# An encoder layer on eight cores: the own block's last four outputs in pairs, and weight and bias loads placed in tokens that are no longer used

## The chip, the cores and the metric

The kernel runs as one program on the 8 cores of one Trainium2 chip. Each core computes 128 of the 1024 tokens and streams all weights for itself; the cores do not exchange anything. The metric is the device time of the slowest core in microseconds, lower is better.

## The reference, cut to what matters

One layer of a hybrid encoder (sequence 1024, width 1024, float32). Three token mixers share one projection of the normalised input; two of them are bidirectional chunked linear attentions (HGRN2 with 4 heads of key width 128, GLA with 4 heads of key width 64, value width 128), the third is a 2-D neighbourhood attention with 8 heads of width 64 and a bias per head.

```python
h = rmsnorm(x, norm1_w) * (1 + scale1) + shift1
p = h @ w_in                                  # q, k, v, forget gates, output gates, merge gates
o_na  = neighborhood_attention(na_q, na_k, na_v, na_rpb)
o_gla = gla_branch(gla_q, gla_k, gla_v, gla_g, ...)     # o = o_intra + q_dec @ state, forward and backward
o_hg  = hgrn2_branch(hg_q, hg_f, hg_i, hg_g, ...)
merged = g_na*(o_na@w_proj_na) + g_gla*(o_gla@w_proj_gla) + g_hg*(o_hg@w_proj_hgrn)
x = x + gate1 * (merged @ w_out)
h = rmsnorm(x, norm2_w) * (1 + scale2) + shift2
x = x + gate2 * ((silu(h @ w_ffn_gate) * (h @ w_ffn_up)) @ w_ffn_down)
return rmsnorm(x, final_norm_w)
```

## The kernel before

**Data.** The core's own 128 tokens are block `OWN` = 3 of 8 blocks. `HS` holds the normalised input of all 8 blocks, transposed: 16 rows of 1024 columns (rows 0 to 7 the high part, 8 to 15 the low part of each float), 64 KB a partition. Values and keys of all blocks are needed only up to piece `P_GV1` (the last GLA value piece); after it the neighbourhood attention's keys and values (`P_NK`, `P_NV`) read blocks 1 to 5 alone, and after `LAST_HS` (= `P_NV[1]`) only the own block is read.

**Pieces.** The work is a fixed list of 79 pieces, w0 to w78, each with one load of weights of up to 1 MB (128 partitions of 2048 floats). The ones that matter here: w10 `P_GV1`; w11, w12 `P_HQ` and w13 `P_GQ` (queries); w14, w15 `P_NK`; w16, w17 `P_NV`; w18, w19 `P_NQ`; w20 to w23 `P_G` (output gates); w24 to w35 `P_GATE` (merge gates); w36 to w41 `P_PR` (branch projections); w42 to w45 `P_OUT`; w46 to w67 `P_UP`; w68 to w78 `P_DN`. Each core runs them in this order on each engine; no engine reorders.

**One piece.** SyncE issues the load into a buffer `RAW`, ScalarE copies it to its high part `HI` (`high_part`, L942), VectorE subtracts to get the low part `LO` in the buffer itself (`low_part`, L544), and TensorE makes three products of high and low parts per term (`split_product`, L601). A few pieces (`RAW_ONLY`) are used in plain float32.

**Buffers.** `RAW` has 4 ring buffers from the start. Ten more are opened when some other tile is no longer needed (`JOINS`): two named spread lie in the unused blocks of `HS` (8 rows of 256 columns, so a load into one has 1 KB runs instead of 8 KB) and open after `LAST_HS`; further pairs open after the outputs of the own block (keys), after the attention (na), and later. `STREAM` is the order of the loads. A loop at module level gives each load the buffer that came free first, and SyncE then waits, in that one order, for the piece that used the buffer before. The 8 biases of the attention (`BIAS`, 320 KB each) are issued two at a time ahead of w21 to w24, after `LAST_HS`; the wait for the gate rows (`gt_ready`, L511) stands ahead of w26.

**The own block.** `outputs()` runs once, in w17's last unit (`OA_AT`). For each of 8 heads it sums three products in `PM`: the scores `A` by the own values `VO` (L760), and the decayed queries `QD` by the states `SS` in two directions (L761, L762). A float32 product takes two instructions here. Heads 0 to 3 use all 128 rows of the array. Heads 4 to 7 are GLA heads of width 64 (`HEADS`): their two `QD` products use rows 0 to 63 (heads 4 and 6) or rows 64 to 127 (heads 5 and 7), the `A` product all 128. `PLACE` puts head 4 and head 6 in the first half of `PM`, heads 5 and 7 in the second. The level scores (`gram`, L748) have the same heads, rows and halves, one product each. After the outputs come w18 to w20, then the attention: ten pieces, w20 to w29 (`attend`), each with one head's scores (L775) and one head's transposed probabilities (L718).

Of the kernel before, what the change touches and what calls it, by code (L numbers as in the profile page):

```python
# [9 lines left out]
ACT = mybir.ActivationFunctionType  # L10
ALU = mybir.AluOpType

NCORES = 8
P = 128
D = 1024
T = 1024
KD = D // P
HALF = 512
COLS = 2048
RING = 4  # L20
RAWS = RING + 10
SPREAD = (RING, RING + 1)
# [73 lines left out]
def ring_no(p, u):  # L96
# [19 lines left out]
JOINS = [("spread", LAST_HS, P_GATE[-1]), ("keys", P_NV[1], NP), ("na", P_G[0] + 9, P_PR[-1]), ("bias", P_GATE[-1], NP),  # L116
         ("gates", P_PR[-1], NP)]
ROOM_OF = {RING + 2 * n + j: name for n, (name, _, _) in enumerate(JOINS) for j in range(2)}
UNTIL = {RING + 2 * n + j: until for n, (_, _, until) in enumerate(JOINS) for j in range(2)}

SLOT, BEFORE, NTH_LOAD = {}, {}, {}
# [5 lines left out]
_free += [(JOINS[(k - RING) // 2][1] + 1, k) for k in range(RING, RAWS)]  # L127
for _e in STREAM:
    _free = [f for f in _free if _e[0] != "w" or _e[1] <= UNTIL.get(f[1], NP)]
    _free.sort(key=lambda f: f[0])  # L130
    _at, _k = _free.pop(0)
    if _e[0] == "w":
        _from = max(_from, int(_at) if _at < 2 else math.ceil(_at))
    SLOT[_e], BEFORE[_e] = _k, _last.get(_k)
    _last[_k] = _e
    _loads[_k] += 1
    NTH_LOAD[_e] = _loads[_k]
    if _e[0] == "w":

# [27 lines left out]


# [57 lines left out]
def build(nc, cvec, prm, cst, xt, xo, stream, lup, bias, nfin, nwb, out):  # L226
    ctx = ExitStack()
    with ctx:
# [90 lines left out]
        raw_place = [raw_at + k * COLS * 4 for k in range(RING)] + [chunk(0), chunk(7) + NAT * 4]  # L319
# [104 lines left out]
        PAIRS = [at(f"PAIR{j}", chunk(15) if j == 7 else chunk(j) + 1024, [P, 2, 256]) for j in range(8)]  # L424
        GATES, GG = PAIRS[0:6], PAIRS[6:8]
        BIAS = [at(f"BIAS{h}", chunk(8 + h) if h < 7 else ss_at, [P, NAT]) for h in range(8)]
# [33 lines left out]
        def _(sp):  # L460
# [3 lines left out]
            for s, e in enumerate(STREAM):  # L464
# [30 lines left out]
                if e == ("w", P_G[1]):  # L495

                    sp.wait_ge(unit_done, UNITS_TO[LAST_HS])
# [86 lines left out]
        def _(pe):  # L584
# [167 lines left out]
            def outputs():  # L752
# [174 lines left out]
        def _(act):  # L927
# [223 lines left out]
            for p in range(NP):  # L1151
# [61 lines left out]
                if p == NA_AT + NA_STEPS - 1:  # L1213

                    act.wait_ge(og_ready, 1)
                    for j in range(2):
                        own(act, F(GG[j][:, :, :], GG[j][:, :, :], ACT.Sigmoid), sigg_ready)
                    for j in range(GATES_RAW // 2):
                        own(act, F(GATES[j][:, :, :], GATES[j][:, :, :], ACT.Sigmoid), sigm_ready)
# [48 lines left out]
        def _(dve):  # L1268
# [225 lines left out]
            def head_gates(ready, n, semaphore):  # L1494
                dve.wait_ge(ready, n)
                for j in range(2):
                    o = O[:, 4 * j:4 * j + 4, :].rearrange("p (a c) b -> p a (c b)", c=2)
                    ins = tt(o, o, GG[j][:, :, :], ALU.mult)
                    own(dve, ins, dve_step if j == 0 else semaphore)

            def attend(k):
                if k < 8:
# [6 lines left out]
                    step(dve.tensor_tensor_reduce(NS[m][:, :], PG[:, 0:NAT], BIAS[k][:, :], 1.0, -3.0e38, ALU.add, ALU.max,  # L1509
# [21 lines left out]
            def merge(p):  # L1531
# [6 lines left out]
                step(tt(mg if b == 0 else TM[:, :], bank(p, 0)[:, :], GATES[2 * b + half].rearrange("p a b -> p (a b)"), ALU.mult))  # L1538
# [291 lines left out]
```

## Time and profile before

| | |
|---|---|
| Time, median of 2 runs | 574.49 us (564.91 and 584.07) |
| Time of the profiled execution | 563.8 us |
| Its span, slowest core (core 7) | 562.0 us |
| Spans of all cores | 560.3 to 562.0 us |
| Granted TensorE clock, mean per core | 0.995 to 0.997 |
| Busy: TensorE, VectorE, ScalarE, GpSimd | 538.1, 406.7, 317.6, 15.2 us |
| HBM read | 116.76 MB |

The profiled execution took 1.8 us more than the span of its slowest core. Times in the rows below are from the start of core 7's span. PE is TensorE's products, PEld its weight loads, DVE VectorE, ACT ScalarE, SPq SyncE's queue. Ends of TensorE's products are modelled, so the starts of its weight loads are the surer measure of its pace.

### The profile page before, as it was taken

To read this page: it belongs to the slowest core of one execution; us is meant where nothing else is said; L and a number is where in the kernel's file an instruction comes from. 1 tells how busy PE (TensorE), PEld (TensorE's weight loads), DVE (VectorE), ACT (ScalarE), POOL (GpSimd) and SP (SyncE) were. 2 spreads that over 40 slices of the span, in tenths; PEclk is the share of its full clock that TensorE was granted. 3 is DMA by queue.
4 is the path that set the end of the run, shared out by engine and by line. 5 is a ranking of instruction groups with operands and counts; after the bars stand their busy time and mean duration, and the time that the engine had idled before them with its cause. 6 is when DMAs were issued, how large, how long until landed. Compare 5 with 4: busy or idle time off the path is not lost.

```text
span 562.0 us, 9273 instructions; the slowest of 8 cores (560.3 to 562.0 us)
## 1 busy us (share of the span) xinstructions
PE 538.1 (96%) x3700; PEld 471.2 (84%) x3700; DVE 406.7 (72%) x633; ACT 317.6 (57%) x412; POOL 15.2 (3%) x18
## 2 busy tenths in 40 slices
PE   4898999999999999999999999999999999999994
PEld 1287899888876898899999999787997889999883
DVE  3277766898776665688577954777689568999883
ACT  5543443423325553765645346876995378888851
POOL 0000000000000000001122100000000000000000
PEclk9999999999999999999999999999999999999997
DMA  8988896721340615507322229999999999999941
GB/s 242 339 264 251 232 287 202 212 82 42 112 143 9 207 57 176 199 1 186 126 76 76 72 78 266 338 316 332 319 290 312 343 308 341 350 342 310 341 174 37
DMA packets 21938, 117.88 MB, mean 210 GB/s; under 512 B 2168, under 2 KB 6664, under 8 KB 9096
## 3 DMA queue, kind: packets, MB, share of 16 engines
q1 hardware_dynamic: 21896, 117.30, 65.2%
q8 instruction: 29, 0.48, 0.3%
q14 instruction: 13, 0.11, 0.1%
HBM read 116.76 MB, written 0.53 MB: 209 GB/s over the span
## 4 chain that ended last, share of the span: by engine, by line
PE 81%; ACT 6%; DVE 6%; DMA 3%; issue 3%; SPq 0%; DVEq 0%; ACTq 0%
PE BANK L601 56%; PE PG L704 5%; DMA XT<-in_xt 3%; ACT HI L942 3%; PE PG L731 2%; PE PM L718 2%; PE PG L748 2%; PE BANK L624 2%; PE PG L775 2%; PE BANK L660 1%; DVE LO L544 1%; DVE XT L1323 1%; PE BANK L678 1%; PE PG L797 1%; PE BANK L833 1%
## 5 line engine op out<-in xcount | busy, mean ns | idle before, releaser
L544 DVE TENSOR_TENSOR LO<-RAW,HI 128x2048 fp32r<-128x2048 f32 x72 | 162.0, 2258 | 19.1 <-ACT HI L942 17.9
L601 PE MATMUL BANK<-HI,HS 128*128 128x256 f32 x880 | 162.1, 286 | 1.6 <-DVE LO L544 1.2
L942 ACT ACTIVATE HI<-RAW 128x2048 fp32r<-128x2048 f32 x72 | 136.1, 1894 | 25.1 <-DMA RAW<-in_stream 16.0
L601 PEld LDWEIGHTS BANK<-HI,HS 128*128 128x128 f32 x880 | 137.0, 192 | 4.8 <-issue 2.4
L601 PE MATMUL BANK<-LO,HS 128*128 128x256 f32 x440 | 124.4, 283 | 0.0
L601 PE MATMUL BANK<-HS,HI 128*128 128x512 f32 (+1 forms) x384 | 110.8, 366 | 0.0
L601 PEld LDWEIGHTS BANK<-LO,HS 128*128 128x128 f32 x440 | 84.3, 192 | 0.0
L601 PEld LDWEIGHTS BANK<-HS,HI 128*128 128x128 f32 x384 | 69.7, 188 | 10.3 <-issue 0.2
L601 PE MATMUL BANK<-HS,LO 128*128 128x512 f32 (+1 forms) x192 | 69.6, 362 | 0.0
L1292 DVE CUSTOM_DVE_ANT_0 RAW<-RAW,CB 128x1024 f32<-128x1024 f32 x36 | 44.1, 1224 | 26.1 <-DMA RAW<-in_stream 25.1
L601 PE MATMUL BANK<-HI,H2H 128*128 128x256 f32 x168 | 48.8, 290 | 0.0
L601 PE MATMUL BANK<-LO,H2H 128*128 128x256 f32 x168 | 47.0, 280 | 0.0
L601 PE MATMUL BANK<-HI,H2L 128*128 128x256 f32 x168 | 47.0, 280 | 0.0
L601 PEld LDWEIGHTS BANK<-HS,LO 128*128 128x128 f32 x192 | 36.1, 188 | 4.7
L601 PEld LDWEIGHTS BANK<-HI,H2L 128*128 128x128 f32 x168 | 31.8, 190 | 0.0
L601 PEld LDWEIGHTS BANK<-HI,H2H 128*128 128x128 f32 x168 | 31.7, 189 | 0.0
L601 PEld LDWEIGHTS BANK<-LO,H2H 128*128 128x128 f32 x168 | 31.7, 188 | 0.0
L564 POOL TENSOR_TENSOR XB<-PXO 128x384 f32<-128x384 f32 x14 | 15.0, 1091 | 299.6 <-DVE QD L1463 263.7
L1033 ACT ACTIVATE FB<-BANK 128x512 f32<-128x512 f32 x8 | 4.8, 598 | 30.5 <-PE BANK L601 15.3
L1365 DVE TENSOR_TENSOR_SCAN PX<-FB,CK 128x128 f32<-128x128 f32 x42 | 17.8, 425 | 5.2 <-ACT FB L1103 3.8
L1014 ACT ACTIVATE V<-BANK 128x256 f32<-128x256 f32 x16 | 6.2, 386 | 24.8 <-PE BANK L601 20.2
L704 PE MATMUL PG<-HI,UH 128*128 128x512 f32 x44 | 17.6, 400 | 0.0
(273 smaller groups left out, 786.6 us busy)
## 6 DMA issues: line engine op xcount, KB each, us to landing
RAW<-in_stream SPq DMA_DIRECT2D x100, 1024.0 KB, 10.7
XT<-in_xt SPq DMA_DIRECT2D x4, 1024.0 KB, 12.7
BIAS<-in_bias SPq DMA_DIRECT2D x8, 320.0 KB, 9.4
RAW<-in_stream SPq DMA_DIRECT2D x2, 512.0 KB, 5.3
G<-gate_rows SPq DMA_DIRECT2D x2, 512.0 KB, 11.2
CSTG<-in_cst SPq DMA_DIRECT2D x1, 640.0 KB, 5.5
CB<-in_c SPq DMA_DIRECT2D x1, 512.0 KB, 3.9
XO<-in_xo SPq DMA_DIRECT2D x1, 512.0 KB, 11.2
```

Source lines behind the costliest of these rows:

```text
L544: ins = engine.tensor_tensor(part(LO, k, *c), part(RAW, k, *c), high_cols(p, *c).bitcast(F32), ALU.subtract)
L564: tell(engine.tensor_tensor(level_half(l, d, half), v[:, :, :, c], r[:, :, :, c], ALU.subtract), diff_ready[d])
L601: last = pe.matmul(to, l, r, start=(k == 0 and m == 0), stop=(k == n - 1 and m == 2))
L624: last = pe.matmul(bank(p, 0)[:, 0:256], MT[:, k, :], RAW[s][:, k * 256:(k + 1) * 256], start=(k == 0), stop=(k == KD - 1))
L704: last = pe.matmul(PG[:, h * HALF:(h + 1) * HALF], l[:, t, :], wt(k, h * HALF, HALF)[r], start=(t == 0 and m == 0), stop=(t == KF - 1 and ...
L718: last = pe.transpose(PM[:, n * P:(n + 1) * P], src, IDENT)
L731: last = pe.matmul(PG[rows, d * P:(d + 1) * P], KDT[:, n, rows], (VA if d == 0 else V)[:, n, cols], start=(m == 0), stop=(m == len(ns) - 1))
L748: return pe.matmul(PG[:, head_cols(h)], XB[2 * l % 4][rows, tile, :], XB[2 * l % 4 + 1][rows, tile, :], start=True, stop=True)
L775: last = pe.matmul(PG[:, lo:hi], NQ[rows, k // 2, :], NK[rows, k // 2, lo:hi], start=True, stop=True)
L942: F(high_cols(p, 0, width), part(RAW, k, 0, width), ACT.Copy).then_inc(hi_done, 1)
L1292: step(dve.tensor_tensor_reduce(w, w, CB[:, :], 1.0, 0.0, ALU.mult, ALU.add, MOD[:, to:to + 1]))
L1365: step(dve.tensor_tensor_scan(PX[:, n, 1:], FB[:, pos * P:(pos + 1) * P], ONES, 1.0, ALU.mult, ALU.mult))
```

## The change

**Outputs in pairs.** `outputs()` keeps heads 0 to 3 as they were, and takes heads 4 and 5 together, then 6 and 7: both `A` products, then both forward `QD` products, then both backward ones. The number of instructions is the same.

**Weight buffers.** `RAW` gets one buffer more. The two spread buffers move to blocks 6 and 7 of `HS` and open after `P_GV1`; a third, in blocks 4 and 5, opens after `LAST_HS`. All later buffer numbers move up by one, so that from w15 on most loads have another buffer. Unused spread buffers are kept for weights (`_e[0] != "w"` in the sort key), so the last load of the modulation's weights (`("ada", 23)`) stays in the ring.

**Biases.** Biases 0 to 2 go to block 0 of `HS`, free after `P_GV1`, and are issued ahead of `("ada", 23)`; 3 to 6 go to blocks 1 and 2, 7 stays where it was, and they are issued ahead of w24 to w27. Seven of the eight now have runs of 512 bytes. `GATES` and `GG` become two rows of 256 columns each, at a distance of 4 KB.

The instructions of `attend` and their order are the same in both kernels, on TensorE, ScalarE and VectorE.

```diff
-RAWS = RING + 10
-SPREAD = (RING, RING + 1)
+RAWS = RING + 11
+SPREAD = (RING, RING + 1, RING + 2)
...
-JOINS = [("spread", LAST_HS, P_GATE[-1]), ("keys", P_NV[1], NP), ("na", P_G[0] + 9, P_PR[-1]), ("bias", P_GATE[-1], NP),
-         ("gates", P_PR[-1], NP)]
+JOINS = [("spread", P_GV1, P_GATE[-1], 2), ("third", P_NV[1] - 0.1, P_GATE[-1], 1), ("keys", P_NV[1], NP, 2),
+         ("na", P_G[0] + 9, P_PR[-1], 2), ("bias", P_GATE[-1], NP, 2), ("gates", P_PR[-1], NP, 2)]
...
-    _free.sort(key=lambda f: f[0])
+    _free.sort(key=lambda f: (f[1] in SPREAD and _e[0] != "w", f[0]))
     _at, _k = _free.pop(0)
+    OPEN_FROM[_e] = _at
...
+BIAS_AT = {}
+for _h, _at in enumerate([P_GV1 + 2] * 3 + [LAST_HS + 1] * 5):
+    _e = next(e for e in STREAM if OPEN_FROM[e] >= _at)
+    if _h > 4:
+        _e = STREAM[STREAM.index(_e) + _h - 4]
+    BIAS_AT.setdefault(_e, []).append(_h)
...
-        raw_place = [raw_at + k * COLS * 4 for k in range(RING)] + [chunk(0), chunk(7) + NAT * 4]
+        raw_place = [raw_at + k * COLS * 4 for k in range(RING)] + [chunk(0) + 2 * P * 4, chunk(8) + 2 * P * 4, chunk(8)]
...
                     if name == "spread":
+                        sp.wait_ge(unit_done, UNITS_TO[P_GV1])
+                    if name == "third":
                         sp.wait_ge(unit_done, UNITS_TO[LAST_HS])
...
-                if e[0] == "w" and P_G[1] <= e[1] < P_G[1] + 4:
-                    j = e[1] - P_G[1]
-                    if j == 3:
-                        sp.wait_ge(pm_done, PM_AT["oa"] + 1)
-                    for h in (2 * j, 2 * j + 1):
-                        sp.dma_start(BIAS[h][:, :], bias[h]).then_inc(x_bias_ld[j], 16)
+                if e in BIAS_AT:
+                    for h in BIAS_AT[e]:
+                        sp.wait_ge(unit_done, UNITS_TO[P_GV1 if h < 3 else LAST_HS])
+                        if h == 7:
+                            sp.wait_ge(pm_done, PM_AT["oa"] + 1)
+                        sp.dma_start(BIAS[h], by_block(bias[h])).then_inc(x_bias_ld[h // 2], 16)
...
-                for h, (tile, rows) in enumerate(HEADS):
-                    to = PM[:, head_cols(h)]
-                    pe.matmul(to, A[:, PLACE[h], :], VO[:, h // 4, (h % 4) * P:(h % 4 + 1) * P], start=True, stop=False)
-                    pe.matmul(to, QD[0][rows, tile, :], SS[rows, tile, 0, :], start=False, stop=False)
-                    last = pe.matmul(to, QD[1][rows, tile, :], SS[rows, tile, 1, :], start=False, stop=True)
+                for group in ((0,), (1,), (2,), (3,), (4, 5), (6, 7)):
+                    heads = [(PM[:, head_cols(h)], h) + HEADS[h] for h in group]
+                    for to, h, tile, rows in heads:
+                        pe.matmul(to, A[:, PLACE[h], :], VO[:, h // 4, (h % 4) * P:(h % 4 + 1) * P], start=True, stop=False)
+                    for d in range(2):
+                        for to, h, tile, rows in heads:
+                            last = pe.matmul(to, QD[d][rows, tile, :], SS[rows, tile, d, :], start=False, stop=(d == 1))
```

TensorE, `outputs()`, from head 3 to head 5 before (a row is one product; `VO,A` uses 128 rows of the array, for heads 4 to 7 `SS,QD` uses 64):

```order
L760 MATMUL PM<-VO,A 128x128
L761 MATMUL PM<-SS,QD_111 128x128
L762 MATMUL PM<-SS,QD_112 128x128
L760 MATMUL PM<-VO,A 128x128
L761 MATMUL PM<-SS,QD_111 128x128
L762 MATMUL PM<-SS,QD_112 128x128
L760 MATMUL PM<-VO,A 128x128
L761 MATMUL PM<-SS,QD_111 128x128
L762 MATMUL PM<-SS,QD_112 128x128
```

and after, from head 3 to the end of `outputs()`:

```order
L774 MATMUL PM<-VO,A 128x128
L777 MATMUL PM<-SS,QD_113 128x128
L777 MATMUL PM<-SS,QD_114 128x128
L774 MATMUL PM<-VO,A 128x128 x2
L777 MATMUL PM<-SS,QD_113 128x128 x2
L777 MATMUL PM<-SS,QD_114 128x128 x2
L774 MATMUL PM<-VO,A 128x128 x2
L777 MATMUL PM<-SS,QD_113 128x128 x2
L777 MATMUL PM<-SS,QD_114 128x128 x2
```

Where a `VO,A` product stood between every two `SS,QD` products of these heads, four `SS,QD` products now follow each other, of alternating heads.

SyncE, from the load of w14 (`RAW2`) on, before; `RAW0` is w15, `RAW3` w16, `RAW1` the modulation's `("ada", 23)`, then `RAW2` w17, `RAW0` w18, `RAW3` w19, `RAW1` w20, `RAW4` w21:

```order
L531 DMA RAW2_52<-in_stream 128x2048 [waits unit_done]
L531 DMA RAW0_50<-in_stream 128x2048 [waits unit_done]
L501 DMA NW_181<-in_nwb 128x256 [waits unit_done]
L531 DMA RAW3_53<-in_stream 128x2048
L531 DMA RAW1_51<-in_stream 128x2048 [waits unit_done]
L531 DMA RAW2_52<-in_stream 128x2048 [waits unit_done]
L531 DMA RAW0_50<-in_stream 128x2048 [waits unit_done]
L531 DMA RAW3_53<-in_stream 128x2048 [waits unit_done]
L531 DMA RAW1_51<-in_stream 128x2048 [waits ada_used]
L508 DMA BIAS0_173<-in_bias 128x640 [waits unit_done]
L508 DMA BIAS1_174<-in_bias 128x640
L531 DMA RAW4_54<-in_stream 128x8x256
```

and after, again from w14 (`RAW2`) on; `RAW4` is w15, `RAW5` w16, `RAW0` `("ada", 23)`, then w17, w18, w19, w20 (`RAW4`), w21 (`RAW5`):

```order
L544 DMA RAW2_52<-in_stream 128x2048 [waits unit_done]
L544 DMA RAW4_54<-in_stream 128x8x256 [waits unit_done]
L514 DMA NW_169<-in_nwb 128x256 [waits unit_done]
L544 DMA RAW5_55<-in_stream 128x8x256
L521 DMA GONE_167<-in_bias 128x5x128 [waits unit_done] x3
L544 DMA RAW0_50<-in_stream 128x2048
L544 DMA RAW3_53<-in_stream 128x2048 [waits unit_done]
L544 DMA RAW1_51<-in_stream 128x2048 [waits unit_done]
L544 DMA RAW2_52<-in_stream 128x2048 [waits unit_done]
L544 DMA RAW4_54<-in_stream 128x8x256 [waits unit_done]
L544 DMA RAW5_55<-in_stream 128x8x256 [waits unit_done]
L544 DMA RAW0_50<-in_stream 128x2048 [waits ada_used]
```

w15, `NW` and w16 no longer wait for later pieces than w14 does, three biases follow, and w20 and w21 wait for w15 and w16 instead of `("ada", 23)` and `LAST_HS`.

## Rows read from the trace of the kernel before

**Rows 1.** The page, part 1: busy time and share of the span.

```profile
PE 538.1 (96%) x3700; PEld 471.2 (84%) x3700; DVE 406.7 (72%) x633; ACT 317.6 (57%) x412; POOL 15.2 (3%) x18
```

**Rows 2.** The chain of waits, 343 to 440 us: start, length, engine and line.

```profile
343.18 8.83 PE BANK L601 x72
...
384.81 1.29 PE PG L775 x4
386.12 0.82 DVE NS L1509
...
436.24 3.07 PE BANK L601 x12
```

**Rows 3.** Windows on the outputs (heads 0-3, heads 4-7) and one level of scores.

```profile
336.19:338.88 2.69, 2.69 (x27) 2.69 (x26) 2.25 (x1) 1.47 (x2) 0.00 (x0) 1.00 0.52 161
338.88:343.11 4.23, 4.23 (x27) 3.26 (x25) 2.29 (x1) 0.82 (x1) 0.00 (x0) 1.00 0.85 230
325.83:327.57 1.74, 1.74 (x19) 1.50 (x17) 0.00 (x0) 0.38 (x1) 0.00 (x0) 1.00 0.00 0
```

**Rows 4.** TensorE's weight loads in time, from head 3's last to head 5's first.

```profile
338.65 0.30 PEld L762 LDWEIGHTS PM<-SS,QD 128*128 128x128 f32 x2
338.88 0.30 PEld L760 LDWEIGHTS PM<-VO,A 128*128 128x128 f32 x2
339.30 0.29 PEld L761 LDWEIGHTS PM<-SS,QD 64*128 64x128 f32 x2
339.52 0.30 PEld L762 LDWEIGHTS PM<-SS,QD 64*128 64x128 f32 x2
339.94 0.30 PEld L760 LDWEIGHTS PM<-VO,A 128*128 128x128 f32 x2
```

**Rows 5.** What TensorE waited for, 386 to 436 us (total, times, longest).

```profile
PE BANK L601 <- DVE LO L544: 1.2, 2, 0.9
PE PM L718 <- DVE NS L1519: 0.8, 1, 0.8
```

**Rows 6.** What ScalarE waited for, 332 to 450 us: the one DMA row.

```profile
ACT HI L942 <- DMA RAW<-in_stream: 11.0, 5, 6.7
```

**Rows 7.** Single loads by issue time: 222.4, 213.5, 253.2, 525.6 us; last: landing.

```profile
RAW<-in_stream SPq DMA_DIRECT2D x1, 1024.0 KB, 4.8
RAW<-in_stream SPq DMA_DIRECT2D x1, 1024.0 KB, 5.6
RAW<-in_stream SPq DMA_DIRECT2D x1, 1024.0 KB, 5.7
RAW<-in_stream SPq DMA_DIRECT2D x1, 1024.0 KB, 17.0
```

**Rows 8.** First key weights in time: ScalarE split, VectorE split, TensorE's first weight load.

```profile
258.88 1.91 ACT L942 ACTIVATE HI<-RAW 128x2048 fp32r<-128x2048 f32 x1 [3.97 <-DMA RAW<-in_stream]
...
260.90 2.29 DVE L544 TENSOR_TENSOR LO<-RAW,HI 128x2048 fp32r<-128x2048 f32 x1 [1.81 <-ACT HI L942]
...
264.76 0.19 PEld L601 LDWEIGHTS BANK<-HS,HI 128*128 128x128 f32 x1
```

**Rows 9.** The last weight piece in time: ScalarE, VectorE, TensorE's weight loads.

```profile
542.69 1.92 ACT L942 ACTIVATE HI<-RAW 128x2048 fp32r<-128x2048 f32 x1 [0.77 <-PE PG L704]
...
544.63 2.29 DVE L544 TENSOR_TENSOR LO<-RAW,HI 128x2048 fp32r<-128x2048 f32 x1 [0.40 <-ACT HI L942]
...
550.60 0.19 PEld L704 LDWEIGHTS PG<-HI,UH 128*128 128x128 f32 x1
```

**Rows 10.** Windows over the loads' stretches; last columns clock, DMA share, GB/s.

```profile
358.00:396.00 38.00, 37.18 (x286) 31.09 (x285) 29.31 (x47) 28.21 (x36) 0.00 (x0) 1.00 1.00 329
421.00:525.00 104.00, 102.80 (x724) 96.00 (x723) 88.69 (x99) 75.39 (x95) 0.00 (x0) 1.00 1.00 329
```

**Rows 11.** SyncE's queue: one wait of it, 332 to 462 us.

```profile
SPq L511 <- ACT GT L1211: 9.9, 1, 9.9
```

**Rows 12.** VectorE's low part of w21, in a spread buffer.

```profile
351.47 2.29 DVE L544 TENSOR_TENSOR LO<-RAW,HI 128x2048 fp32r<-128x2048 f32 x1
```

More of the change, by code:

```diff
@@ L112 @@
            20: 8.8, 21: 9.4, 22: 9.7, 23: 17.5}
-JOINS = [("spread", LAST_HS, P_GATE[-1]), ("keys", P_NV[1], NP), ("na", P_G[0] + 9, P_PR[-1]), ("bias", P_GATE[-1], NP),
-         ("gates", P_PR[-1], NP)]
-ROOM_OF = {RING + 2 * n + j: name for n, (name, _, _) in enumerate(JOINS) for j in range(2)}
-UNTIL = {RING + 2 * n + j: until for n, (_, _, until) in enumerate(JOINS) for j in range(2)}
-SLOT, BEFORE, NTH_LOAD = {}, {}, {}
+JOINS = [("spread", P_GV1, P_GATE[-1], 2), ("third", P_NV[1] - 0.1, P_GATE[-1], 1), ("keys", P_NV[1], NP, 2),
+         ("na", P_G[0] + 9, P_PR[-1], 2), ("bias", P_GATE[-1], NP, 2), ("gates", P_PR[-1], NP, 2)]
+ROOMS = [(name, at, until) for name, at, until, n in JOINS for _ in range(n)]
+ROOM_OF = {RING + k: name for k, (name, _, _) in enumerate(ROOMS)}
+UNTIL = {RING + k: until for k, (_, _, until) in enumerate(ROOMS)}
+SLOT, BEFORE, NTH_LOAD, OPEN_FROM = {}, {}, {}, {}
 _last, _loads = {}, [0] * RAWS
@@ L126 @@
 _free, _from = [(-1, k) for k in range(RING)], 0
-_free += [(JOINS[(k - RING) // 2][1] + 1, k) for k in range(RING, RAWS)]
+_free += [(ROOMS[k - RING][1] + 1, k) for k in range(RING, RAWS)]
 for _e in STREAM:
     _free = [f for f in _free if _e[0] != "w" or _e[1] <= UNTIL.get(f[1], NP)]
-    _free.sort(key=lambda f: f[0])
+    _free.sort(key=lambda f: (f[1] in SPREAD and _e[0] != "w", f[0]))
     _at, _k = _free.pop(0)
+    OPEN_FROM[_e] = _at
     if _e[0] == "w":
@@ L420, in build @@
         FAR = CK[:, CK_FAR:CK_FAR + NOTH * 8].rearrange("p (b c) -> p b c", c=8)
-        PAIRS = [at(f"PAIR{j}", chunk(15) if j == 7 else chunk(j) + 1024, [P, 2, 256]) for j in range(8)]
-        GATES, GG = PAIRS[0:6], PAIRS[6:8]
-        BIAS = [at(f"BIAS{h}", chunk(8 + h) if h < 7 else ss_at, [P, NAT]) for h in range(8)]
+        by_block = lambda ap: ap.rearrange("p (a b) -> p a b", b=P)
+        GONE = at("GONE", hs_at, [P, 16, T])
+        two_rows = lambda r, q: GONE[:, r:r + 2, q * P:q * P + 256]
+        GATES = [two_rows(2 * (j % 3), 4 if j < 3 else 1) for j in range(6)]
+        GG = [two_rows(6, 4), two_rows(11, 1)]
+        BIAS = [GONE[:, r:r + 5, q * P:(q + 1) * P] for r, q in ((0, 0), (5, 0), (10, 0), (0, 1), (6, 1), (0, 2), (6, 2))]
+        BIAS.append(by_block(at("BIAS7", ss_at, [P, NAT])[:, :]))
         NW = at("NW", q_at + 4096, [P, 2, P])
@@ L494, in _ @@
                     sp.dma_start(LUP[:, :, :, :], lup).then_inc(lup_ld, 16)
-                if e == ("w", P_G[1]):
-                    sp.wait_ge(unit_done, UNITS_TO[LAST_HS])
                 if e == ("w", P_NV[0]):
@@ L1216, in _ @@
                     for j in range(2):
-                        own(act, F(GG[j][:, :, :], GG[j][:, :, :], ACT.Sigmoid), sigg_ready)
+                        own(act, F(GG[j], GG[j], ACT.Sigmoid), sigg_ready)
                     for j in range(GATES_RAW // 2):
-                        own(act, F(GATES[j][:, :, :], GATES[j][:, :, :], ACT.Sigmoid), sigm_ready)
+                        own(act, F(GATES[j], GATES[j], ACT.Sigmoid), sigm_ready)
                 if p == P_PR[0]:
@@ L1497, in head_gates @@
                     o = O[:, 4 * j:4 * j + 4, :].rearrange("p (a c) b -> p a (c b)", c=2)
-                    ins = tt(o, o, GG[j][:, :, :], ALU.mult)
+                    ins = tt(o, o, GG[j], ALU.mult)
                     own(dve, ins, dve_step if j == 0 else semaphore)
@@ L1508, in attend @@
                     m = k % 2
-                    step(dve.tensor_tensor_reduce(NS[m][:, :], PG[:, 0:NAT], BIAS[k][:, :], 1.0, -3.0e38, ALU.add, ALU.max,
+                    step(dve.tensor_tensor_reduce(by_block(NS[m][:, :]), by_block(PG[:, 0:NAT]), BIAS[k], 1.0, -3.0e38, ALU.add, ALU.max,
                                                   SM[:, 16 + m:17 + m]))
@@ L1537, in merge @@
                 mg = MG[:, 4 * half:4 * half + 4, :].rearrange("p a b -> p (a b)")
-                step(tt(mg if b == 0 else TM[:, :], bank(p, 0)[:, :], GATES[2 * b + half].rearrange("p a b -> p (a b)"), ALU.mult))
+                by_gate = lambda ap: ap.rearrange("p (a b) -> p a b", b=256)
+                step(tt(by_gate(mg if b == 0 else TM[:, :]), by_gate(bank(p, 0)[:, :]), GATES[2 * b + half], ALU.mult))
                 dve.sem_inc(bank_free[ring_no(p, 0) % NBANK], 1)
```

## The prediction

> **What bounds the kernel now.** I read the page first, then the chain of waits, then the stretches around the lines that the change touches. TensorE is busy 538 of 562 us [rows 1], and in the second half the DMA engines are full as well [rows 10]. Up to 386 us the chain is TensorE's; three pieces follow the outputs at 343.18 for 8.83 us with nothing between [rows 2]. At 386.12 it changes to VectorE and, until 436.24, runs through ScalarE and VectorE. That hides how near TensorE is there: in these 50 us it waits 1.2 + 0.8 = 2.0 us in all [rows 5]. So a microsecond that TensorE saves before 386 counts, since the chain after it starts from TensorE's own scores (384.81, then 386.12) [rows 2], and a load that comes earlier counts only where someone waited for it.
>
> **The outputs in pairs.** The eight heads take 2.69 us for heads 0 to 3 and 4.23 us for heads 4 to 7, with the same number of instructions [rows 3]. The weight loads show why. Inside a product they start 0.11 us apart (338.65 to 338.88 is 0.23 us for two). Where the rows in use change from 128 to 64, two instructions take 339.30 - 338.88 = 0.42 us, and where they change back 339.94 - 339.52 = 0.42 us; without a change 339.52 - 339.30 = 0.22 us [rows 4]. A change costs 0.20 us, heads 4 to 7 make 8 of them, 1.6 us: 4 x 6 x 0.112 + 1.6 = 4.3 us, against 4.23 measured.
>
> The pairs leave 4 changes, which takes 4 x 0.20 = 0.8 us off. Then the 64-row products themselves: today both of one head use the same half of the array. In the level scores eight such instructions follow each other in alternating halves, as they will in a pair. That group has 8 full instructions (0.89 us at 0.112) and takes 1.74 us [rows 3], so 0.85 us remain for one change in, eight 64-row instructions and one change out. Less 0.4 us for the changes, that is 0.45 us for eight, half of 8 x 0.11 = 0.88: the halves run side by side. A pair then costs 4 x 0.112 + 0.85 = 1.30 us, two cost 2.60 us, and the saving is 4.23 - 2.60 = **1.6 us**. The bounds are 0.8 us (changes alone) and 1.6; below 0.8 I see no reason, since the work is the same. I take 1.6, as the nearest row has the same heads, row halves, PSUM halves and order of instructions. The Trainium skill, in TensorEngine Tiling (Array Packing), Restrictions and Gotchas, speaks against pairs: different row tiles cannot use one PSUM bank at the same time. That rule would bring the saving down to the 0.8 us of the changes where a pair shared a bank; `PLACE` puts heads 4 and 5, and 6 and 7, into different halves of `PM`, as in the level scores, where the trace shows the overlap.
>
> All of it is on the path: TensorE went from product to product before and after. What waits for the outputs moves with them. ScalarE's squares start from the outputs, VectorE's norms from the squares, and the transposes of the queries from w18 to w20, which TensorE reaches 1.6 us earlier.
>
> **The loads.** w15 and w16 are issued right behind w14 (253.2 us) instead of 3.6 and 9.4 us later, and w20, w21 and three biases move from after 332 us to before it. Nobody on the path waited for them. From 332 to 450 us ScalarE waits five times for a load, 11.0 us in all [rows 6], but the longest, 6.7 us, is in the output projections, where the weights are split well before TensorE comes to them, and TensorE's own waits are for VectorE alone [rows 5]. Gain 0.
>
> How much the DMA engines win is also less than the 2 MB and 1 MB that go ahead. SyncE stands at the gate rows for 9.9 us, until 357.9 [rows 11], ahead of w26. Before, w20 to w25 and eight biases, 8.9 MB, were issued from 332 us until then, 27 us at 329 GB/s [rows 10], so the engines worked through that wait. Now w22 to w25 and four biases, 5.5 MB, are, 17 us: the engines run dry near 350 and start again when the gate rows are there. Of the 10 us of lead most goes in this wait. Cost of the pieces: loads in 1 KB runs. The stretch 358 to 396 has two of them and two broadcasts, 421 to 525 has none, and both move 329 GB/s [rows 10], so I take 0; SyncE's own time for one is hidden by its waits. Biases in 512-byte runs, 0.3 MB each, lie beside an idle or slack queue: 0. The strided `GATES`, `GG` and biases: reads of as many elements with more than one run; VectorE took 2.29 us for `LO` in a spread buffer [rows 12] and in plain ones [rows 8, 9], I take 0.
>
> **The tail.** The DMA engines are full from 421 to 525 [rows 10] and the last load takes 17.0 us to land [rows 7], so I ask whether TensorE can end earlier than they let it. The last piece is split from 542.69 and has its low part at 544.63 + 2.29 = 546.9, and TensorE begins it at 550.60 [rows 9]. Even if the loads came no earlier at all, 3.7 us of cover is more than 1.6. Nothing else becomes late.
>
> **Sum.** 562.0 - 1.6 = 560.4 us of span, plus the 1.8 us around it: **562.2 us**, 0.3% less than the profiled execution's 563.8. The two runs shown stand 1.1 and 20.3 us above that execution and their median 10.7; the profile of one execution has no reason for this, and the change none to alter it.
>
> **Rivals.**
>
> (a) Only the changes of mode are saved: 0.8 us, 563.0. It needs the accumulating pair to run one after the other, unlike the scores.
>
> (b) The saving is lost: after 386 the chain is ScalarE's and VectorE's, and if they were behind with work of their own, not with TensorE's, TensorE would wait 1.6 us more there. Against it: VectorE itself waits for the scores at 386. 563.8.
>
> (c) Earlier loads let ScalarE split earlier and some of TensorE's 2.0 us of waits in 386 to 436 go too [rows 5]: 562.2 - 2.0 = 560.2. Against it: the order of ScalarE's and VectorE's instructions is the same and no load was late there.
>
> (d) Slower: w15, `NW` and w16 share the DMA engines with w14, the one load at this place that ScalarE waits for. w14's high part starts at 258.88, right when it lands, its low part ends at 263.19, and TensorE's first weight load from it is at 264.76, 1.6 us later [rows 8]. A load alone took 4.8 us and one with a second right behind it 5.6; w14 took 5.7 [rows 7]. If the engines served the queued loads evenly, 3.1 MB at 329 GB/s would bring w14 in only after 9.6 us, 3.9 us later than now, and TensorE would lose 3.9 - 1.6 = 2.3 us, and if the latency stands on top (4.8 us for a load alone [rows 7] less 3.2 us of its transfer, 1.6 us) 3.9 us. With the pairs' gain that gives 562.2 + 3.9 = 566.1. It decides from a landing 1.6 us later than now. Against it: 5.6 us with a follower. The Trainium skill, in DMA: Bandwidth & Descriptors, Queues, rings and completion order, has each engine take its descriptors in ring order, though a later one may finish first; by that rule w14 stays ahead and (d) does not happen.
>
> (e) The change does not do what it says: for "attention one head at a time" that is so, as `attend` is issued in the same order in both kernels. It is worth nothing either way.
>
> **How the numbers follow.** The forecast 562.2: 0.65. (a) 0.08, (b) 0.10, (c) 0.08, (d) 0.05; 0.04 for what I do not see. The cases by themselves lie between 560.2 and 566.1. The low end is 560.5. The upper end must take in that the time is given as a median of a few runs: of the two shown one is 19 us above the other, and a median of two with one such run would be near 564.9 - 1.6 + 9.6 = 573; so 574. A difference from no change can be told here from about 2% on. No case but a shift of the runs reaches that: faster 0.05, same 0.92, slower 0.03.
>
> **What would show it.** Right: heads 4 to 7 of the outputs in 2.6 us, four gaps of 0.2 us in the weight loads, w18 to w20 right behind them as before; the chain still TensorE's up to the seventh head's scores, 1.6 us earlier; TensorE's waits in the 50 us after it as now; w14 landed within 6.5 us; no wait of ScalarE for a load between 337 and 430; a dip of the DMA share around 350 to 357 us; TensorE's last piece 1.6 us earlier, with the low part still 2 us or more ahead. Wrong: heads 4 to 7 in 3.4 us (a), the key weights' first product later (d), or longer waits of TensorE between 386 and 436 (b).

## The result and the profile after

| | before | after |
|---|---|---|
| Time, median | 564.49 us (8 runs) | 562.04 us (9 runs, 561.82 to 562.73) |
| Profiled execution, span of its slowest core | 563.8, 562.0 us | 561.84, 560.0 us |
| Spans of all cores in it | 560.3 to 562.0 us | 558.1 to 560.0 us |

The ratio is 0.9961, with a 95% interval of 0.995 to 0.9972: 2.2 us less (1.6 to 2.8), not told from no change at 2%. The forecast was 562.2 us. The runs of before stretch from 563.75 to 584.07 us; the one of 584.07 is left out of the ratio, since one half of the chip ran at a lower clock in it, as it did (0.93 to 0.96 on cores 4 to 7) in nearly all runs of the first two groups of experiments, before included, so that times there are compared only inside a group and can't settle a difference of 1 or 2 us. What the argument takes from those groups are stretches of the traces, above all on cores 0 to 3.

Of the changed kernel, part 1 of the page on core 3 (engine, busy us, share of the span, instructions), which answers to [rows 1], and the DMA share in 40 slices of 14 us:

```profile
PE 536.0 (96%) x3700; PEld 469.7 (84%) x3700; DVE 406.8 (73%) x633; ACT 317.8 (57%) x412; POOL 15.2 (3%) x18
...
DMA  8977795511321434507932027799979999999950
```

TensorE is busy 2.1 us less on this core than on core 7 of before (538.1; core 1, just as long in its span, has 537.5), all other engines as before. The dip in the DMA share that was forecast is there: in 350 to 357 us the engines are 0.70 busy where they were full in before (0.99). The next three views are the outputs: windows of heads 0 to 3 and 4 to 7 (length, TensorE busy, weight loads, and so on; last clock, DMA share, GB/s), TensorE's weight loads in time, and the chain of waits after them, for [rows 3], [rows 4] and [rows 2].

```profile
335.38:338.06 2.68, 2.68 (x26) 2.68 (x25) 2.24 (x1) 2.19 (x2) 0.00 (x0) 1.00 0.45 162
338.06:340.64 2.58, 2.58 (x27) 2.10 (x25) 2.29 (x1) 0.11 (x1) 0.00 (x0) 1.00 0.96 270
```

```profile
338.07 0.53 PEld L774 LDWEIGHTS PM<-VO,A 128*128 128x128 f32 x4
338.71 0.52 PEld L777 LDWEIGHTS PM<-SS,QD 64*128 64x128 f32 x8
339.36 0.52 PEld L774 LDWEIGHTS PM<-VO,A 128*128 128x128 f32 x4
340.00 0.52 PEld L777 LDWEIGHTS PM<-SS,QD 64*128 64x128 f32 x8
340.64 0.30 PEld L614 LDWEIGHTS BANK<-HI,HS 128*128 128x128 f32 x2
```

```profile
340.72 8.83 PE BANK L614 x72
...
382.34 1.29 PE PG L790 x4
383.65 0.82 DVE NS L1524
```

Heads 4 to 7 take 2.58 us in place of 4.23, on every core. Four changes of mode are left, and in each pair the four 64-row products, eight instructions, fill 0.65 us with their two changes. From the first product after the outputs to the seventh head's scores it is 382.34 - 340.72 = 41.62 us, as in before (384.81 - 343.18 = 41.63): all of the 1.65 us arrives there.

What TensorE waited for in the next 50 us, against [rows 5]. ScalarE has no row for a load between 334 and 430 us. Below them, from before on core 7, are ScalarE's splits of w20 and w24 with the idle time ahead of each; both waited for their load:

```profile
PE BANK L614 <- DVE LO L557: 1.4, 3, 0.9
PE PM L731 <- DVE NS L1534: 0.8, 1, 0.8
```

```profile
337.79 1.91 ACT L942 ACTIVATE HI<-RAW 128x2048 fp32r<-128x2048 f32 x1 [0.90 <-DMA RAW<-in_stream]
...
363.24 1.92 ACT L942 ACTIVATE HI<-RAW 128x2048 fp32r<-128x2048 f32 x1 [1.23 <-DMA RAW<-in_stream]
```

That last row of before matters most, as the experiments show: w24 was split the moment it landed. In the changed kernel it landed 8.6 to 9.5 us ahead of its split on all eight cores.

The first key weights, w14, on core 1 of the changed kernel: landing, ScalarE's split, TensorE's first weight load from it, against [rows 7] and [rows 8].

```profile
RAW<-in_stream SPq DMA_DIRECT2D x1, 1024.0 KB, 7.6
```

```profile
260.51 1.91 ACT L957 ACTIVATE HI<-RAW 128x2048 fp32r<-128x2048 f32 x1 [5.84 <-DMA RAW<-in_stream]
...
264.87 0.19 PEld L614 LDWEIGHTS BANK<-HS,HI 128*128 128x128 f32 x1 [0.29 <-DVE LO L557]
```

w14 took 4.9 to 7.6 us to land (before: 4.8 to 5.8), and on cores 1 and 3 TensorE now starts on it 0.36 and 0.09 us late.

The last piece, in time, against [rows 9]. Its low part ends at 546.84, 2.3 us ahead of its first weight load at 549.14, which is 1.46 us earlier than in before.

```profile
542.59 1.92 ACT L957 ACTIVATE HI<-RAW 128x2048 fp32r<-128x2048 f32 x1 [0.51 <-DMA RAW<-in_stream]
...
542.11 4.73 DVE L557 TENSOR_TENSOR LO<-RAW,HI 128x2048 fp32r<-128x2048 f32 x2 [0.20 <-ACT HI L957]
...
549.14 0.19 PEld L717 LDWEIGHTS PG<-HI,UH 128*128 128x128 f32 x1
```

Between them the chain on core 3 has a piece that was not forecast: w48's load, and ScalarE's split of it the moment it landed. VectorE makes its low part ahead of the residual, and the norm's stage behind that took 3.8 us on this core and 3.0 to 3.3 on the others (before: 3.0 to 3.8, so it is not new).

```profile
433.10 11.85 DMA RAW<-in_stream
...
444.97 1.92 ACT HI L957
```

So one thing is explained, 1.65 us, and two are asked: what does each part of the change do alone, and where is the rest of the 2.2 us?

### The profile page after: what moved, and what is told of

The parts are those of the page before. It is cut to its first block, busy times and chain, and to the rows that moved or that the text cites. A ratio compares the mean times of both kernels' runs of the same rounds, so it can differ in the third digit from the quotient of the medians.

```text
span 560.0 us, 9275 instructions; the slowest of 8 cores (558.1 to 560.0 us)
## 1 busy us (share of the span) xinstructions
PE 536.0 (96%) x3700; PEld 469.7 (84%) x3700; DVE 406.8 (73%) x633; ACT 317.8 (57%) x412; POOL 15.2 (3%) x18
## 4 chain that ended last, share of the span: by engine, by line
PE 77%; DMA 7%; ACT 6%; DVE 6%; issue 2%; SPq 0%; ACTq 0%; DVEq 0%
PE BANK L614 55%; PE PG L717 5%; DMA RAW<-in_stream 4%; DMA XT<-in_xt 3%; ACT HI L957 3%; PE PG L744 2%; PE PM L731 2%; PE PG L761 2%; PE PG L790 2%; PE BANK L673 1%; DVE LO L557 1%; DVE XT L1338 1%; PE BANK L691 1%; PE PG L812 1%; PE BANK L848 1%
## 5 line engine op out<-in xcount | busy, mean ns | idle before, releaser
L614 PE MATMUL BANK<-HI,H2H 128*128 128x256 f32 x168 | 48.7, 290 | 0.0
L614 PE MATMUL BANK<-LO,H2H 128*128 128x256 f32 x168 | 46.9, 279 | 0.0
L614 PE MATMUL BANK<-HI,H2L 128*128 128x256 f32 x168 | 46.9, 279 | 0.0
```

The costliest lines, as they stand in the source:

```text
L614: last = pe.matmul(to, l, r, start=(k == 0 and m == 0), stop=(k == n - 1 and m == 2))
```

## Experiments

Twelve runs in three groups, each group on one chip (before takes 586, 577 and 578 us on them). "Pairs alone" is the kernel before with the new outputs, "loads alone" the changed kernel with the old ones; a control is an unchanged kernel run again beside the others. The stretch named "to the seventh scores" is that from the first product behind the outputs to the seventh head's scores, 41.63 us in both kernels.

### The parts by themselves

The pairs alone (the `outputs()` of the change in the kernel before), first run:

> The kernel before with the outputs in pairs and nothing of the loads. Theory 1 (the whole gain is the pairs', 1.65 us of heads 4 to 7): heads 4 to 7 in 2.6 us, time 0.997 of before, 1.6 us less, on every core. Theory 2 (the measured 2.2 to 2.4 us have a second part of 0.6 us from the loads): 0.997 here too, and the missing 0.6 us in the run with the loads only. Theory 3 (the saving of the outputs is lost between 386 and 436 us and the loads brought everything): 1.000. w14 should land within 5.8 us of its issue, and TensorE's gap ahead of the first product with the key weights should be 0.12 us on all cores, since w15 is not right behind it.

The loads alone (the changed kernel with this in `outputs()`):

```diff
-                for group in ((0,), (1,), (2,), (3,), (4, 5), (6, 7)):
...
+                for h, (tile, rows) in enumerate(HEADS):
+                    to = PM[:, head_cols(h)]
```

> The changed kernel with the outputs head by head as before: only the third weight buffer, the three biases ahead, and the strided gates, GG and biases are left. Theory 1: 1.000 of before (0 +- 0.3 us), since nobody on the path waits for these loads. Theory 2: 0.999, 0.6 us less. Theory 3: 0.996. Rival (d) in small: w14 lands up to 7.6 us after its issue on the cores that are latest, and TensorE has a gap of 0.2 to 0.5 us ahead of its first product with the key weights on two or three cores, which would take up to 0.4 us back.

Measured: pairs alone 585.5 us, loads alone 586.51, before 586.14 in the same group. Heads 4 to 7 took 2.58 us with the pairs on cores 0 to 3 (2.85 to 3.01 on cores 4 to 7, with the lower clock) and 4.23 us with the loads alone, as expected. But with the pairs alone the stretch to the seventh scores grew on all eight cores, to 42.0 to 44.9 us; with the loads alone it was 41.63 or 41.64 on all. None of the three theories had this. So the pairs were run again, beside the kernel before as a control with a trace:

> The kernel before, unchanged, as a control with a trace of its own on the chip of this group. The theory on the loads (they have hardly any slack behind the outputs, so that the pairs alone make w22 to w24 late) expects here what the first trace showed: 41.63 us from the end of the outputs to TensorE's scores of the seventh head on all cores, w24 landed 0 to 1 us ahead of its high part. If the delay is the chip's and not the pairs', more than 41.63 us here too. Time 1.000.

> The pairs alone once more, beside that control. In its first run the stretch from the outputs' end to the seventh head's scores took 42.0 to 44.9 us in place of 41.63 on all eight cores, while the loads alone and the changed outputs with the loads kept 41.63 on the same chip. Theory A (w22 to w24 have no slack for outputs that end 1.65 us earlier; the loads' part buys it): more than 41.63 here again on most cores, by 0.4 to 3 us, ScalarE with new waits of 1 to 2.7 us for these loads, the time 0.998 to 1.000 of before, so that less than half the saving arrives. Theory B (the loads are worth nothing, as predicted; the chip of the first group was the cause): 41.63 and 0.997.

Measured: control 577.31 us, pairs alone 578.16, before 577.25. The stretch was 41.62 to 41.74 us in the control and 42.4 to 45.0 with the pairs alone. Core 3 of both, first the control: its two products' starts, and what ScalarE waited for from 335 to 387 us (total, times, longest); TensorE has no wait for VectorE in this stretch.

```profile
342.62 0.51 PE L601 MATMUL BANK<-HI,HS 128*128 128x256 f32 x2
...
384.35 1.34 PE L775 MATMUL PG<-NK,NQ 64*128 64x512 f32 x4
```

```profile
ACT HI L942 <- DMA RAW<-in_stream: 2.5, 2, 1.7
```

The pairs alone: the same two starts, the waits of ScalarE and of TensorE, and windows with the granted clock (third from the end).

```profile
340.81 0.51 PE L601 MATMUL BANK<-HI,HS 128*128 128x256 f32 x2
...
385.80 1.34 PE L777 MATMUL PG<-NK,NQ 64*128 64x512 f32 x4
```

```profile
ACT HI L944 <- DMA RAW<-in_stream: 4.0, 4, 2.2
```

```profile
PE PM L718 <- DVE NS L1521: 1.7, 2, 1.2
```

```profile
359.00:366.00 7.00, 6.58 (x45) 5.46 (x44) 4.67 (x7) 4.55 (x7) 0.00 (x0) 1.00 1.04 353
366.00:368.10 2.10, 0.88 (x4) 0.37 (x2) 2.06 (x4) 1.90 (x4) 0.00 (x0) 1.00 0.96 348
368.10:370.80 2.70, 2.68 (x25) 2.44 (x25) 2.42 (x4) 2.55 (x5) 0.00 (x0) 0.66 0.98 341
370.80:372.40 1.60, 1.60 (x10) 1.34 (x7) 1.35 (x3) 1.43 (x2) 0.00 (x0) 0.51 1.02 277
```

Two things are to be read here. First, TensorE came 1.8 us earlier to w18 and 1.45 us **later** to the seventh scores. w22, w23 and w24 now are all split the moment they land, ScalarE's softmax work and VectorE's behind it come late, and TensorE waits 1.7 us for them. Second, on this core the stretch grew by 3.3 us, twice the wait: behind it the granted clock is 0.66 for 2.7 us and 0.51 (the level of 1.2 GHz) for 1.6 us, which costs 2.7 x 0.34 + 1.6 x 0.49 = 1.7 us more. That is the exception, though. On the other seven cores TensorE waited 0.7 to 2.0 us, the clock stayed at 1.00, and the stretch grew by the wait alone; and core 3 of the first run with the pairs alone waited still longer, also at 1.00:

```profile
PE PM L718 <- DVE NS L1521: 3.0, 3, 1.8
```

Core 3 is the worst core in both runs. Taken from the start of the outputs to the seventh scores, so that their own saving is in it, all cores read:

| | us |
|---|---|
| before | 48.5 |
| before, control of the second group | 48.5, on two cores 48.7 |
| loads alone | 48.5 |
| pairs alone, first run | 47.5 to 48.7, core 3 50.1 |
| pairs alone, second run | 47.6 to 49.1, core 3 50.3 |
| changed kernel, and its control of the third group | 46.9 |

Theory A holds, theory B falls. Of the 1.65 us the pairs alone keep at most 1.0 on a core, and in each run they come later than before on two of eight (in the first on one of these by 0.1 us only). In the time of the slowest core no gain is shown (578.16 against 577.25 us, 585.5 against 586.14), but these times are too coarse for it.

### Which part of the loads

The changed kernel with all eight biases behind `LAST_HS`, two at a time ahead of w21 to w24:

```diff
-BIAS_AT = {}
-for _h, _at in enumerate([P_GV1 + 2] * 3 + [LAST_HS + 1] * 5):
...
+BIAS_AT = {("w", P_G[1] + n): [2 * n, 2 * n + 1] for n in range(4)}
...
-                        sp.wait_ge(unit_done, UNITS_TO[P_GV1 if h < 3 else LAST_HS])
+                        sp.wait_ge(unit_done, UNITS_TO[LAST_HS])
```

> Which part of the loads buys the slack: the changed kernel with the third buffer, but all eight biases issued at their old places, behind the last history piece (332 us). Theory A1 (any 3 us of lead is enough): w24 keeps 5 to 7 us of its 9 us of margin, the stretch to the seventh head's scores stays 41.63 us, the time is that of the changed kernel. Theory A2 (the biases ahead are needed too): w23 or w24 has no margin left and the stretch grows by 0.4 us or more.

Beside it the changed kernel as a control:

> The changed kernel, unchanged, as a control with a trace on the chip of this group. From the outputs' end to the seventh head's scores 41.63 us on all cores, w20 to w25 landed 8 us or more ahead of their high parts, w14 landed up to 7.6 us after its issue on about half of the cores. Time 0.996 of before, 1.6 to 2.4 us less.

Measured: the control 576.0 us and before 577.97, ratio 0.9963 (0.995 to 0.9976), stretch 41.62 to 41.64 us; the other one 581.93 us, ratio 1.006 (1.0043 to 1.0077), stretch 45.2 to 47.8 us. That is A2's direction, at nine times or more the least size that it named (0.4 us). Its core 0: SyncE's wait ahead of the biases, then what ScalarE and TensorE waited for from 335 and 341 to 389 us, and windows.

```profile
SPq L513 <- PE BANK L609: 36.9, 1, 36.9
```

```profile
ACT HI L952 <- DMA RAW<-in_stream: 6.1, 4, 3.5
```

```profile
PE PM L726 <- DVE NS L1529: 3.1, 1, 3.1
```

```profile
360.00:365.00 5.00, 1.87 (x7) 1.20 (x8) 3.60 (x5) 3.23 (x6) 0.00 (x0) 0.80 1.00 315
365.00:370.00 5.00, 5.00 (x26) 5.00 (x25) 3.14 (x6) 4.68 (x6) 0.00 (x0) 0.51 0.97 324
```

The third buffer was there, but SyncE stood 36.9 us at the first bias with w21 behind it in its queue: w21 was issued at 336.8 us in place of 318, w24 at 355.5 in place of 342, and landed at 364.9 in place of 352.0 (the control's core 0). So the experiment did not take the lead of the biases alone; it took that of w21 to w25 too. What it shows is the price of a late w24. Counted from the end of the outputs, w24 landed after 19.6 to 20.6 us in the control of the second group, and TensorE lost 0 to 0.1 us; after 20.6 to 22.7 us with the pairs alone, 0.7 to 3.4 us; after 22.2 to 24.4 us here, 3.6 to 6.2 us. Here the clock fell on all eight cores behind waits of 2.0 to 3.5 us: from 341 to 389 us its mean is 0.93 on cores 0 and 6 and 0.96 on the others, which is about 3.4 and 1.7 us. The ranges touch, so w24's landing alone does not fix the loss of one core; w22 and w23 were split as they landed too. In the changed kernel w24 lies landed for 8.6 to 9.5 us before its split. Whether the third buffer would be enough with the biases behind the weights in the queue was not tried.

### The order of the outputs

The pairs in the kernel before, with both directions of one head, then both of the other (against the pairs' own code):

```diff
-                    for d in range(2):
-                        for to, h, tile, rows in heads:
+                    for to, h, tile, rows in heads:
+                        for d in range(2):
```

> The kernel before with pairs in which only the mode changes are saved: VO of both heads, then both QD products of the first head, then both of the second, so that two that follow each other share a row half except at one place of three, where the halves change. If the halves run side by side only when they alternate, heads 4 to 7 take 4.23 - 0.8 = 3.4 us, less up to 0.2 us for the one alternation in each pair; the starts of the QD products are 0.11 us apart inside a head. If what the pairs save beyond the mode changes comes from something else than the alternation, 2.6 us as in the changed kernel. The time: 0.998 to 0.9985 by the first, 0.997 by the second.

The changed kernel with the order `A` products of 4 and 5, `QD` products of 4 and 5, of 6 and 7, `A` products of 6 and 7:

```diff
...
+                for pair in ((4, 5), (6, 7)):
                     for d in range(2):
...
+                        for h in pair:
+                            qs(h, d)
+                vo(6)
+                last = vo(7)
```

> The changed kernel with the outputs of heads 4 to 7 in another order: VO of 4 and 5, the QD products of 4 and 5 alternating, those of 6 and 7 alternating, then VO of 6 and 7. That leaves two changes between 128 and 64 rows in place of four. If a change costs 0.20 us each, heads 4 to 7 take 2.58 - 0.4 = 2.2 us and the time is 0.4 us less than the changed kernel's, 0.9955 of before against 0.996. If the cost lies with the eight 64-row instructions and not with the changes, 2.6 us as now.

TensorE's weight loads in time, head by head (core 0), then with two changes (core 2):

```profile
338.33 0.53 PEld L761 LDWEIGHTS PM<-VO,A 128*128 128x128 f32 x4
338.98 0.53 PEld L764 LDWEIGHTS PM<-SS,QD 64*128 64x128 f32 x8
339.63 0.52 PEld L761 LDWEIGHTS PM<-VO,A 128*128 128x128 f32 x4
```

```profile
338.74 0.53 PEld L772 LDWEIGHTS PM<-VO,A 128*128 128x128 f32 x4
339.38 0.97 PEld L777 LDWEIGHTS PM<-SS,QD 64*128 64x128 f32 x16
340.48 0.52 PEld L772 LDWEIGHTS PM<-VO,A 128*128 128x128 f32 x4
```

Head by head, heads 4 to 7 took 2.59 us, not 3.4 (cores 0 to 3), although the order gives four instructions for one half and then four for the other. The eight starts lie in four pairs 0.014 us apart, with 0.11 us from pair to pair. The records do not say which half a start belongs to; that a pair is one of each half is inferred, since four instructions of one half alone start 0.11 us apart in before [rows 4]. So rival (a) would not have come true even with this order. What counts is the changes of mode (two less, 2.18 us: 0.20 each, as forecast) and that both halves have products between two changes, not their alternation. Times: 585.45 and 585.41 us, before 586.14. The version with two changes of mode has the loads as well, and was expected 2.6 us under before; its time, 0.7 us less, does not show that.

### w14 and what is queued beside it

w15, `NW` and w16 held back, then w15 put ahead of w14, both on the changed kernel:

```diff
                     if name == "spread":
-                        sp.wait_ge(unit_done, UNITS_TO[P_GV1])
+                        sp.wait_ge(unit_done, UNITS_TO[P_HQ[0]])
```

> The changed kernel with w15, NW and w16 held back until the units of the first query piece are through, so that they are not right behind w14. If w15 behind it is what delays w14 on some cores (a neighbour's follower ahead of it), w14 lands within 6.0 us on all cores and the gap ahead of the first product with the key weights is 0.12 us everywhere, where the changed kernel has up to 7.6 us and 0.48 us. If those cores' loads are slow for another reason, both stay. The slowest core wins 0 to 0.4 us: 0.9955 to 0.996 of before.

```diff
+                if e == ("w", P_NK[0]):
+                    held = (part(RAW, SLOT[e], 0, width), src, raw_ld[SLOT[e]])
+                    continue
                 sp.dma_start(part(RAW, SLOT[e], 0, width), src).then_inc(raw_ld[SLOT[e]], 16)
+                if e == ("w", P_NK[1]):
+                    sp.dma_start(held[0], held[1]).then_inc(held[2], 16)
```

> The suspected cost of rival (d) doubled: w15 is issued ahead of w14, so that a whole MB stands in front of the load for which TensorE has 1.6 us of cover. If the DMA engines take the queued loads in order, w14 lands about 3 us (1 MB at 329 GB/s) later, 7.8 to 10.5 us after the time at which it was issued before, and TensorE's gap ahead of the first product with the key weights grows from 0.12 us to 3.0 - 1.6 = 1.4 us or more, up to 4 us on the later core of a pair: 0.999 to 1.002 of before. If later loads take an even share whatever their order, w14's landing is as in the changed kernel, 5 to 7.6 us, and the gap 0.12 to 0.5 us.

Held back, w14 landed in 4.6 to 6.0 us and the gap was 0.12 us on all cores: what stands behind w14 does delay it. In the changed kernel it does so on one core of each pair of neighbours. Cores 0 to 7 had 4.9, 7.6, 5.4, 7.3, 7.1, 5.0, 5.0 and 6.7 us, and in its control 6.9, 4.9, 4.9, 6.9, 4.9, 7.2, 4.9 and 6.5: of 0 and 1, 2 and 3, 4 and 5, 6 and 7 the one that issued w14 later, counted from its own start, is the slow one, eight times of eight; in three more traces with the same order of loads it is so in 11 pairs of 12. I take it that its load stands behind the neighbour's w14 **and** w15. That is argued, not shown: the traces of two cores have no common clock that would show who came first, and no run left a neighbour idle. The kernel as a whole took 577.54 us against 577.25 of before, where 2.3 to 2.6 us less was expected: in this group's times neither this gain nor that of the whole change is to be seen.

With w15 ahead, TensorE waited 2.2 us on core 0, the earlier one of its pair, and 5.4 us on core 2, the later one of its pair (from 255 to 275 us), and on core 2 the clock fell behind the wait, as it did on all cores but core 5:

```profile
PE BANK L619 <- DVE LO L562: 2.2, 1, 2.2
```

```profile
PE BANK L619 <- DVE LO L562: 5.4, 1, 5.4
```

```profile
270.10:274.10 4.00, 3.94 (x15) 3.95 (x16) 3.93 (x5) 2.60 (x3) 2.71 (x2) 0.50 1.00 237
```

From 255 to 285 us the mean granted clock is 0.89 on five cores and 0.94 on two, which is about 3.4 and 1.7 us, behind waits of 2.2 to 5.4 us; core 5 waited 2.0 us and kept 1.00. The time was 583.09 us, against 577.97 of before and 576.0 of the changed kernel: 7.1 us for two loads in the wrong order. The expectation for queued loads in order holds in its direction and was too small (a gap of 1.4 to 4 us), as it did not count the clock and counted too little for the neighbour.

### All together

The two changes of mode, w15 held back, and this, so that VectorE does not stand at w48's load with the residuals behind it:

```diff
-    return P_UP[2] - P_OUT[0] if p == P_OUT[0] else 0
+    return P_UP[1] - P_OUT[0] if p == P_OUT[0] else 0
```

> A version meant to beat both: the changed kernel with the outputs' order of two changes (2.18 us for heads 4 to 7), w15 held back as above, and the low part of w48 behind the residuals that wait in VectorE for nothing else. Expected: outputs -0.4 us, w14 0 to -0.4 us on the slowest core, the norm stage 3.0 to 3.1 us on all cores in place of up to 3.8. Together 0.4 to 1.2 us less than the changed kernel: 0.994 to 0.995 of before. If the low part of w48 comes too late for its product, TensorE gets a wait in the first up-projection pieces and this one is no faster than the changed kernel.

> The version meant to beat both, beside the changed kernel on the same chip: outputs 0.4 us shorter by two changes of mode in place of four, w15 not behind w14, the low part of w48 behind the residuals. Expected 0.4 to 1.2 us less than the changed kernel, and 2.0 to 3.4 us less than before: 0.994 to 0.9965. If only the two changes of mode count, 0.4 us less.

Measured: 576.53 us where before had 577.25, then 576.1 us where the changed kernel had 576.0 and before 577.97 (0.9965, 0.9954 to 0.9977). Heads 4 to 7 took 2.18 us, w14 landed within 6.1 us, and the time is that of the changed kernel. In this third group the time behind the norm is set by the granted clock: in 455 to 560 us core 1 of the changed kernel's control has 0.83, where 455 to 550 had 1.00 in its first trace.

```profile
455.00:560.00 105.00, 105.00 (x669) 99.09 (x668) 81.22 (x78) 73.30 (x85) 0.00 (x0) 0.83 0.79 263
```

```profile
455.00:550.00 95.00, 95.00 (x681) 88.96 (x682) 81.13 (x78) 73.62 (x85) 0.00 (x0) 1.00 0.89 297
```

From the norm's product (`PM` from `RDIAG`, at 454.8 us on core 3 of the first trace) to the end it is 116.8 to 119.2 us in the control and 117.0 to 119.6 here, against 104.9 to 105.2 in the first trace. A gain of 0.4 us is not to be seen beside that, and this version is not shown to beat the changed kernel. What the residuals win is not shown either: the norm's stage was 3.0 to 3.1 us on all cores here and 3.0 to 3.6 in the control.

## Why the prediction was right, and where it was wrong

**The pairs: right.** 1.6 us forecast, 1.65 measured on every core of the changed kernel, and in the other kernels with these pairs wherever the clock was full. The price of a mode change, 0.20 us, was confirmed by taking away two more (0.40). The rule of the Trainium skill that was weighed there, in TensorEngine Tiling (Array Packing), Restrictions and Gotchas, was not put to a test, as every order that ran keeps the two heads of a pair in different halves of `PM`.

**The loads: "Gain 0" was wrong beside the pairs.** Alone they are worth nothing (48.5 us to the seventh scores in either case), as the prediction said. But it took the two parts one by one and added them, and they do not add: without the loads' part at most 1.0 of the 1.65 us arrives, and on the worst core the loss is greater than the saving, since w24 was split as it landed in before and w22 and w23 lay landed for only 1.3 and 0.5 us (core 7). "Nobody on the path waited for them" was true of a TensorE that comes at 343 us, and the prediction asked for slack only at the last piece. The question what becomes late next, which it put to the tail alone, had to be put to each load behind the outputs, where w24's row in before says 1.23 us of wait already. So "Nothing else becomes late" is the step that failed: it holds because of the loads' part and not without it. That the forecast time came out all the same is luck in this respect, as the change brought along the very lead that the prediction had priced at nothing. Rival (b), the saving lost between 386 and 436 us, named the wrong place and cause: the pairs alone lose it between 350 and 372 us, to loads.

**(d): the direction was right in small, and the bound on w14 missed.** It was to land within 6.5 us and took up to 7.6; cores 1 and 3 lost 0.36 and 0.09 us of the gain, and they are the two longest (560.0 us). The prediction took the price of a follower from core 7 alone, 5.6 us [rows 7]. The same load took 4.8 to 7.4 us on the eight cores of that trace, which goes with the neighbours' loads as above. By the rule in DMA: Bandwidth & Descriptors, Queues, rings and completion order, of the Trainium skill, each engine takes descriptors in ring order: the run with w15 ahead agrees (w14 landed 8.8 to 12.1 us after its issue). The landings by pairs of cores suggest that another core's loads come between.

**The tail and TensorE's waits: as forecast.** 2.3 us of lead at the last piece (2 or more forecast), waits of 1.4 and 0.8 us from 384 to 434 us against 1.2 and 0.8.

**The sum.** 2.2 us (1.6 to 2.8) on the first chip and 2.0 us (ratio 0.9963) on the third, against 1.6. The 1.65 us of the pairs lie inside both intervals. In the two first traces the mean over the cores at the start of the outputs differs by 0.47 us already, and their w14 is issued 0.5 us apart, ahead of anything that the change touches, so I take that part for a difference between two executions. Behind the norm's product the mean to the end is 0.4 us shorter (105.0 to 106.3 us before, 104.9 to 105.2 after), and the cause of that stays open: the three parts, 0.5, 1.65 and 0.4 us, make the 2.5 us by which the mean span is shorter. It may also be that before, with w24 landing as it is wanted, loses a tenth or more there in some executions (41.74 us on two cores of its control); this stays open.

## What to carry to other kernels

Before a saving on the bound engine is counted, list for each load behind it how long it lay landed before its first use; a row that begins the moment its load lands has no slack, and the saving turns into a wait there. Where two parts of a change touch the same stretch, cost each one with the other left out: here the loads alone gain nothing, the pairs alone lose on the worst core, and together they keep all of the 1.65 us. Count a wait of TensorE at its length at least, and from about 2 us on at up to twice that: over all runs 19 cores waited 2.0 us or more behind the outputs or at w14; 15 of them also lost 1.7 or 3.4 us in the clock, and 4 did not.

## What the runs showed of the hardware

- The granted clock of TensorE can fall to 0.5 behind a wait, and does not always: 1.7 us of waits were followed by 4.3 us at 0.66 and 0.51 on one core, while seven others kept 1.00 behind 0.7 to 2.0 us in the same run, and one behind 3.0 us in another. Behind the 3.1 us of the run with the late biases came 5 us at 0.51, behind the 5.4 us of the run with w15 ahead 4 us at 0.50.
- Two neighbouring cores seem to share something on the way of a load. w14 with nothing right behind it took 4.6 to 5.4 us on one core of a pair and 5.9 to 6.0 on the other; with w15 right behind it, in the two traces of the changed kernel, 4.9 to 5.4 and 6.5 to 7.6; with w15 ahead of it 8.8 to 10.0 and 11.8 to 12.1.
- 64-row products in opposite row halves take the same time whether their order alternates by one product or by two (2.58 and 2.59 us for heads 4 to 7), and a change between 128 and 64 rows costs 0.20 us each way.
